# First weights of group A behind fewer copies of u, and the second block's q and zx in other places

### Which function is being tuned?

```python
h = rmsnorm(x, g_norm)
proj = h @ w_in
bg_a, cg_a, v_a, z_a, a_b, g_b, z_b, q_x, z_x = split(proj)
conv_a, new_ctx_a = causal_dwconv(ctx_a, cg_a * v_a, w_conv_a, b_conv_a)      # 3 taps
out_a = bg_a * conv_a * jax.nn.silu(z_a)
u_b = a_b * jax.nn.sigmoid(g_b)
conv_b, new_ctx_b = causal_dwconv(ctx_b, u_b, w_conv_b, b_conv_b)             # 31 taps
out_b = jax.nn.silu(layernorm(conv_b, ln_g, ln_b)) * jax.nn.silu(z_b)
out_x = cross_attn(q, mk, mv) * jax.nn.silu(z_x)                              # 256 memory tokens
return x + jnp.concatenate([out_a, out_b, out_x], -1) @ w_out                 # then a final rmsnorm
```

### What was edited?

The first transfer of A weights waits for the four copies of j = 0 alone, the other two for all of them as before. Block 1's q is projected between the second conv of block 0 and the first A chunk, and copied out by ScalarE after the second tile's exponentials; since block 0's scores still read `qT` then, block 1's q lives in the tile of the decoding tokens' outputs (`outT_s`), which is written later, and one wait on VectorE keeps the two apart. Block 1's zx takes the place that q had, ahead of block 0's output product, and leaves block 1.

```diff
+        qT_of = [qT[:], outT_s[:].rearrange("p k c -> p (k c)").rearrange("p (j c) -> p j c", j=2), qT[:], qT[:]]
...
 # tensor_program, scores
-  lhsT=qT[po:po + 64, jx, t * 128:(t + 1) * 128],
+  lhsT=qT_of[b][po:po + 64, jx, t * 128:(t + 1) * 128],
...
-                project(b, "zx", 0)
+                if b != 1:
+                    project(b, "zx", 0)
                 if b == 0:
                     transposes("s", 0, 0)
-                project(b, "zx", 1)
+                if b != 1:
+                    project(b, "zx", 1)
...
                 scores(b, 1)
                 conv(b, 1)
+                if b == 0:
+                    project(1, "q", 0)
+                    project(1, "q", 1)
                 project(b, "cg", 0)
...
                 if b == 0:
-                    project(1, "q", 0)
-                    project(1, "q", 1)
+                    project(1, "zx", 0)
+                    project(1, "zx", 1)
...
 # scalar_program
             def copy_q(b, j):
-                if b:
+                if b > 1:
                     on.wait_ge(*full("sc", b - 1, 3, 1))
...
-                gate_x(b, 0)
-                gate_x(b, 1)
+                if b != 1:
+                    gate_x(b, 0)
+                    gate_x(b, 1)
...
                     if t == 1:
+                        if b == 0:
+                            copy_q(1, 0)
+                            copy_q(1, 1)
                         copy_cg(b, 0)
...
                 if b == 0:
-                    copy_q(1, 0)
-                    copy_q(1, 1)
+                    gate_x(1, 0)
+                    gate_x(1, 1)
...
 # vector_program
             def attn_out_s(g):
+                on.wait_ge(*full("sc", 1, 3, 1))
                 on.wait_ge(*full("s_o", g))
...
 # pool_program
-                    for j in range(3):
+                    on.wait_ge(d_u4[0], 64 * UI_N[0])
+                    load_wa(0)
+                    for j in (1, 2):
                         on.wait_ge(d_u4[j], 64 * UI_N[0])
-                    for i in range(3):
+                    for i in (1, 2):
                         load_wa(i)
```

More of the change, by code:

```diff
@@ L456, in scores @@
                         po = 64 * hp
-                        i = pe.matmul(banks[hp][:, jx * 256:(jx + 1) * 256], lhsT=qT[po:po + 64, jx, t * 128:(t + 1) * 128],
+                        i = pe.matmul(banks[hp][:, jx * 256:(jx + 1) * 256], lhsT=qT_of[b][po:po + 64, jx, t * 128:(t + 1) * 128],
                                       rhs=KT[po:po + 64, jx, :], start=True, stop=True)
@@ L789, in copy_q @@
             def copy_q(b, j):
-                if b:
+                if b > 1:
                     on.wait_ge(*full("sc", b - 1, 3, 1))
                 on.wait_ge(*full("q", b, j))
-                act.activation(out=qT[:, j, :], in_=bank_of("q", b, j)[:], func=AF.Copy).then_inc(c_q, 1)
+                act.activation(out=qT_of[b][:, j, :], in_=bank_of("q", b, j)[:], func=AF.Copy).then_inc(c_q, 1)
             def gate_x(b, j):
```

### What does the profiler show before the change?

One profiled execution on the slowest core, in us unless ns is written; L12 is line 12 of the kernel. 1 busy time (PEld: TensorE's weight loads), 2 busy tenths in 40 slices (PEclk: granted clock), 3 DMA queues, 4 the chain that ended last, 5 costly groups with the idle time before them and its releaser, 6 DMA issues.

```text
span 354.9 us, 7399 instructions; the slowest of 8 cores (349.4 to 354.9 us)
## 1 busy us (share of the span) xinstructions
PE 323.7 (91%) x2454; PEld 164.7 (46%) x2454; DVE 239.1 (67%) x468; ACT 162.8 (46%) x352; POOL 58.1 (16%) x111
## 2 busy tenths in 40 slices
PE   6799989819989999979999999989999999989991
PEld 2454575404544444455664454345444444445440
DVE  0636389414889576889997824787896703878984
ACT  2563462374413257942633325792532326941251
POOL 1363130300012232022022112001002200000021
PEclk9999999967999999999999999999999999999997
DMA  6999999699969988998000799998000269800024
GB/s 175 300 341 322 279 297 190 129 170 151 162 122 291 218 183 152 256 323 230 2 8 0 186 210 209 252 281 199 2 1 18 61 153 298 249 1 2 0 118 177
DMA packets 27604, 59.64 MB, mean 168 GB/s; under 512 B 3264, under 2 KB 13632, under 8 KB 27552
## 3 DMA queue, kind: packets, MB, share of 16 engines
q1 hardware_dynamic: 21456, 47.64, 47.6%
q0 software_dynamic: 5248, 10.84, 19.4%
q10 hardware_dynamic: 864, 0.69, 0.8%
HBM read 57.30 MB, written 12.32 MB: 196 GB/s over the span
## 4 chain that ended last, share of the span: by engine, by line
PE 60%; DMA 13%; DVE 8%; SPq 7%; issue 7%; ACT 2%; POOL 1%; DVEq 0%; POOLq 0%; ACTq 0%
PE pb L436 33%; PE pb L521 16%; DMA stg<-w_in 7%; SPq L411 4%; PE pb L446 4%; DMA win<-w_in 4%; DMA u<-ud 3%; PE pb L466 2%; SPq L1579 2%; SPq L1585 1%; PE pb L477 1%; PE pb L499 1%; PE pb L457 1%; DVE acc L1152 1%; DVE p L1106 1%
## 5 line engine op out<-in xcount | busy, mean ns | idle before, releaser
L436 PE MATMUL pb<-hT,win 128*128 128x512 bf16 (+1 forms) x832 | 183.1, 373 | 10.9 <-DMA win<-w_in 9.1
L436 PEld LDWEIGHTS pb<-hT,win 128*128 128x128 bf16 x832 | 78.8, 98 | 100.5 <-issue 20.6
L521 PE MATMUL pb<-wout,u 128*128 128x512 bf16 x256 | 56.2, 379 | 0.5 <-DVE sza L1142 0.5
L521 PEld LDWEIGHTS pb<-wout,u 128*128 128x128 bf16 x256 | 24.9, 98 | 30.1 <-issue 0.6
L1097 DVE TENSOR_REDUCE nmx<-pb 128x2 f32<-128x512 f32 x32 | 20.6, 684 | 25.8 <-PE pb L457 25.8
L873 ACT ACTIVATE yq<-stg 128x1024 bf16<-128x1024 f32 x16 | 16.9, 1057 | 39.2 <-DVE stg L1212 39.1
L842 ACT ACTIVATE p<-pb,nmx 128x256 bf16<-128x256 f32 x64 | 29.8, 503 | 4.7 <-DVE nmx L1097 4.7
L1212 DVE TENSOR_TENSOR stg<-stg,pb 128x512 f32<-128x512 f32 x32 | 21.1, 683 | 8.8 <-PE pb L521 8.8
L1203 DVE SCALAR_TENSOR_TENSOR stg<-stg,rs,gfin 128x1024 f32<-128x1024 f32 (+1 forms) x17 | 20.7, 1220 | 7.2 <-POOL rs L1461 6.8
L446 PE MATMUL pb<-u,w 128*32 128x512 bf16 x384 | 23.0, 381 | 0.0
L1045 DVE TENSOR_SCALAR xh<-xpr,rsn 128x1024 bf16<-128x1024 f32 x13 | 9.7, 750 | 15.8 <-POOL rsn L1461 15.8
(11 more groups left out here) (161 smaller groups left out, 403.9 us busy)
## 6 DMA issues: line engine op xcount, KB each, us to landing
stg<-xp SPq DMA_DIRECT2D x16, 512.0 KB, 7.8
yp<-stg SPq DMA_DIRECT2D x15, 512.0 KB, 9.9
stg<-w_in SPq DMA_DIRECT2D x13, 512.0 KB, 11.8
xpr<-xp SPq DMA_DIRECT2D x12, 512.0 KB, 9.5
u<-ud SPq DMA_DIRECT2D x27, 135.0 KB, 4.1
win<-w_in POOLq DMA_DIRECT2D x3, 1024.0 KB, 18.2
stg<-w_mem SPq DMA_DIRECT2D x4, 512.0 KB, 19.1
wout<-w_out POOLq DMA_DIRECT2D x1, 2048.0 KB, 36.1
```

Of the source, the lines that this page charges most:

```text
L436: i = pe.matmul(p[:, cols], lhsT=win[:, c, k, :], rhs=hT[b % 2][:, k, cols], start=(k == 0), stop=(k == 7))
L521: i = pe.matmul(banks[t, half][:], lhsT=o[:, k, t * 128:(t + 1) * 128], rhs=wout[:, k, half * 512:(half + 1) * 512], start=(k == 0), stop= ...
```

### How fast was the old version?

| | |
|---|---|
| time, median of 3 runs | 354.12 us (353.95 to 359.32) |
| the profiled execution's own time | 356.53 us |
| span of its slowest core (core 3) | 354.9 us (all cores 349.4 to 354.9) |
| TensorE busy | 323.7 us, 91% of the span |
| VectorE busy | 239.1 us, 67% |
| ScalarE busy | 162.8 us, 46% |
| GpSimd busy | 58.1 us, 16% |
| granted TensorE clock, mean of core 3 | 0.979 |

### Faster or slower?

The kernel now needs 0.55% less time.

The changed kernel takes 352.76 us (median of 20 runs, 350.99 to 355.27) against 354.23 us of the kernel before on the same chip: a ratio of 0.9945, 95% interval 0.9924 to 0.9966. It is faster by 1.5 us, which is clear of the noise but under 2%, and not by the 8.6 us that were forecast. The profiled execution took 353.25 us with a span of 351.7 us on its slowest core (all cores 344.5 to 351.7).

What follows compares the result with a forecast made beforehand. TensorE was taken to set the pace in the first block: 9.1 + 1.8 = 10.9 us off, about 1 and 1.3 given back, net 8.6, so 354.1 to 345.5 us; 8 times in 10 between 342.5 and 350.

Steps and rivals of the forecast that it cites:

- The wait for A's first weights would be filled: Block 0, after the second conv: early weights and second-block q nearly fill TensorE's 9.07 us wait; 9.1 us off.
- 10.9 less 3.5 less 1: Block 0: 9.1 wait plus 1.8 cold chunk off; 3.5 arrives in the second block; about 1 lost to shared DMA.
- The second block would be shorter for having lost its two zx chunks: Block 1: two zx chunks leave, 3.5 us off, so what the filled wait saves arrives there; 1.3 us given back.
- the 1.3 allowed: Block 1: 1.3 us given back, as the conv comes 3.5 us sooner after the copies of u, issued over 7.54 us.
- The rival named in the prediction: Weights take 17 us or more, block 1 waits for u, half the gain goes: about 349.5 us; within 2%, chance 0.35.

### Why was the prediction wrong?

**The wait for A's first weights would be filled: right.** The forecast was that the first weights, issued once four copies of u have landed, arrive near 71 us, and that q of the second block fills what is left of a wait of 9.07 us, the longest of the eight cores' (5.0 to 9.1). After the change that wait is 0 to 1.9 us on all eight cores, the chunk behind it runs at full clock where there is no wait, and block 0's output product starts at 104.5 us in the median of the cores in place of 110.2. From the latest core to the latest it is 113.5 to 106.0, 7.5 us; the forecast's terms gave 10.9 less 3.5 less 1, so 6.4. The first weights landed 69.5 to 73.4 us into the span, 11.9 to 14.4 us after their issue.

**The second block would be shorter for having lost its two zx chunks: this step failed.** It was put as 3.5 us off, with 1.3 us given back because the conv comes sooner after the copies of u: 2.2 us shorter in all. Measured, the time from the end of block 0's product to the start of block 1's went from 54.4 to 56.6 us: 2.2 us longer. The wait for u is 4.4 us in place of the 1.3 allowed, and the conv after it runs partly cold, 5.6 us up to the first A chunk in place of 4.0. The sum had no term for that. Minus 3.5 us for the two chunks, plus 4.4 of wait and 1.6 of slow convs, makes 2.5 us longer, close to the 2.2 measured. Of the 7.1 us by which the forecast was off, 4.4 are this step (2.2 lost in place of 2.2 won) and 0.7 the start of block 0's product (5.7 in place of 6.4); the other 2 are open.

**What had been overlooked.** The step took TensorE's work as what sets the length of that block. After the change it is set by two transfers, both pegged to the end of block 0's product: the copies of u, issued as it ends, and the second half of the next block's x tiles, issued 12 to 16 us later behind four stores. In the kernel before, the first four copies had landed 5.3 us after the product's end and the conv came at 9.2, so 3.9 us were to spare, and by this estimate taking out 3.5 us of zx alone would have opened hardly a wait. With the new order but the weights issued as late as before, on another chip, the wait for u was 1.6 us, near the 1.3 that the forecast allowed. In the changed kernel the copies land 10.1 us after the product's end, 4.8 us later than before, and it is this that makes the wait 4.4 us. The forecast's 1.3 us was set beside the 7.54 us that issuing all twelve copies takes, of which the first conv needs four; how long they take to land stood in no term. The gate of the x tiles did show before, as 1.6 us of wait at a group of transposes in the median of the cores, under the name of ScalarE.

**Why the transfers did not come forward with the product.** TensorE's course moved 5.7 us ahead, but the stream of transfers ahead of the copies of u moved less: SyncE's loads in it begin when the output weights have landed, and that moved by 1.9 us, from 102.4 to 100.5 in the median of the cores (read at the first load that waits for them). The change had brought only the first of the weight transfers forward by several us; the output weights, last in that line, were issued 1 us earlier. So the last of SyncE's loads, which had landed 0.3 to 3.2 us ahead of the product's end, landed 3.4 to 8.1 us behind it, and the copies meet full DMA engines. They took 6.6 us to land on the changed kernel's slowest core against about 3.1 us on the slowest one before. With 1.8 MB taken out of the traffic ahead of them they took 3.2 us, and the wait for u was gone. The Trainium skill, "DMA: Bandwidth & Descriptors", section "Issuing engines are not separate DMA queues", says that transfers of all issuing engines run on the same 16 DMA engines and interleave. The traces agree: on the changed kernel's slowest core, in the 9.5 us from the issue of those copies to the conv, SyncE's queue took 58% of the engines' time and GpSimd's 45%, and the DMA share around the copies is 0.97 to 1.14 after the change; before, it was 0.51 in the 2.5 us in which the first of them were issued, and 1.07 only in the 3 us behind those.

**The main cause of the measured outcome**, then: the gain of 5.7 us up to block 0's product runs in block 1 into two gates that are opened by transfers, the copies of u and the x tile behind ScalarE, and 2.2 us go back there instead of 2.2 us more being won. The runs show that it takes both. With zx put back into block 1 the wait for u fell to 0.5 us, but block 0's product stood for VectorE (16.2 us in place of 14.0), the wait at the transposes rose to 2.7 us, and the kernel took 1.003 of the time of before. With the traffic thinned alone the wait for u went, the wait at the transposes rose to 2.8 us, and 55.6 us lay between the products. With the x tiles alone issued ahead of the stores the wait at the transposes went; the wait for u was short on six cores, whose product came late in that run (0.1 to 2.4 us), and 51.2 to 51.9 us lay between their products, but on the two cores where it still cost 5.5 and 3.7 us there were 57.4 and 54.3. With the traffic thinned and the x tiles issued ahead of the stores the wait at the transposes was gone too, and of that for u at most 1.1 us was left on any core: 51.2 us between the products, 0.982 of the time of before (0.975 to 0.9889), where the changed kernel beside it stood at 0.997. The 2.2 us that the forecast had counted on, and a little more, are there (54.4 before to 51.2, on two chips), but only with both gates open.

**The rival named in the prediction was near, but half.** It said that the first weights take 17 us or more and hold up what follows, and that zx, once out of block 1, only opens a wait for u; it gave 349.5 us. The slow weights did not come (11.9 to 14.4 us), the wait for u did; the rival did not see the second gate either, and its time, too, was short of the measured 352.8.

**What stays open.** In the profiled executions the slowest core gained 3.2 us (354.9 to 351.7) and the median core 2.8, in the timed runs the median gained 1.5. The slowest core changes from run to run, and the spans of single cores of the changed kernel lie anywhere from 343.2 to 353.7 us. On two of eight profiled cores another 1.2 and 1.7 us went to copies of u in block 2, where two cores of before had 0.7 and 1.1. How much of the difference that makes was not tried. That the copies come late because of the traffic ahead of them was shown by thinning SyncE's loads; what GpSimd's loads of the same time add was not tried either.

### What carries over to other kernels?

Before work is moved out of a stretch, look at which transfers start at its beginning, when they land, and how much is to spare until they are needed; and ask whether the same change makes them land later. Here 3.9 us to spare became a wait of 4.4 us, as 3.5 us of work went out and the copies landed 4.8 us later. When one engine's course is moved forward, the transfers move only if what starts them moves; here 5.7 us against 1.9. And when the profile names an engine as releaser, read that engine's own line: here ScalarE was itself waiting for a load, and with that load issued ahead of four stores the kernel took 0.988 of the time before where the changed kernel took 0.997, a step of 0.9% against the 0.55% of the whole change, though how much of it comes from the wait for u, which was short in that run, is open. The Trainium skill, "Perfetto Trace Analysis", section "Optimization Strategies", advises working on the engines that block the critical path; the trace agrees, with the addition that the blocking engine here had 4.82 us of idle time just before.

### What did the runs show of the hardware?

A wait of 3.88 us for a transfer was followed by a granted clock of 0.66 over the next 3.2 us, a mix of the levels 1.2 and 2.4 GHz, and the conv in it took 2.71 us in place of 1.91; the next conv still took 2.48. On the eight cores of the changed kernel, waits of 2.4 to 4.8 us were followed by a conv of 2.7 to 3.6 us. Here a wait cost more than its length. The Trainium skill, "TensorE: Matmul & The Clock Gate", section "Loop structure matters more than you think", warns that a loop with a long DMA wait between its matmuls runs them cold; this trace agrees.

Sixteen matmuls without use, 3.5 us of TensorE's time, lengthened the stretch between two output products by under 1 us (56.2 to 57.0, on two chips): the wait for u went from 4.0 to 0 us, and the way from the conv to the first A chunk from 5.6 to 4.2, while the wait at the transposes grew from 1.3 to 3.2.

Two x tiles of 512 KB took 14.6 to 18.9 us to land on the eight cores when issued behind four stores of the same size, and 7.9 to 11.8 us when issued ahead of them.
